# Rotary embedding in a two-block transformer kernel: the exchange of halves by SBUF-to-SBUF transfers in place of a permutation product

**Trace summary.** How to read it: one execution, slowest core, us unless ns; L and a number is a source line. 1 busy time by engine, 2 the same in 40 slices (tenths; PEclk the granted TensorE clock), 3 DMA queues, 4 the chain that set the end, 5 groups by cost and what they waited for, 6 DMA issues and landing times.

```text
span 2459.2 us, 43898 instructions
## 1 busy us (share of the span) xinstructions
PE 2323.3 (94%) x18460; PEld 1971.4 (80%) x18460; DVE 1498.7 (61%) x2471; ACT 967.3 (39%) x1650; POOL 76.4 (3%) x148
## 2 busy tenths in 40 slices
PE   8999999999999989877779999999999999999998
PEld 7789889888888766677657888888888887778997
DVE  5656667755577667766556655566654444675654
ACT  2354246522322567442335423223422322455442
POOL 0000000000010000000000000000000000000000
PEclk9999999999999999887999999999999999999999
DMA  8325635344455210000003344455344344213653
GB/s 310 111 86 189 205 103 189 108 149 146 139 198 194 98 65 21 2 4 21 4 34 124 123 143 148 142 182 170 115 151 154 131 167 159 69 35 133 220 182 136
DMA packets 55923, 311.04 MB, mean 126 GB/s; under 512 B 5936, under 2 KB 9392, under 8 KB 28080
## 3 DMA queue, kind: packets, MB, share of 16 engines
q1 hardware_dynamic: 32944, 224.75, 26.5%
q0 software_dynamic: 20736, 75.51, 9.3%
q10 hardware_dynamic: 2048, 7.98, 0.9%
HBM read 307.16 MB, written 1.05 MB: 125 GB/s over the span
## 4 chain that ended last, share of the span: by engine, by line
PE 80%; DVE 11%; ACT 5%; issue 3%; DMA 1%; DVEq 0%; ACTq 0%; SPq 0%
PE bank L1719 16%; PE bank L1726 16%; PE bank L1722 16%; PE bank L1530 6%; PE bank L1814 2%; PE bank L1504 1%; PE bank L1500 1%; PE bank L1497 1%; PE bank L1314 1%; PE bank L1321 1%; PE bank L1317 1%; PE bank L1527 1%; PE bank L1660 1%; PE bank L1390 1%; PE bank L1409 1%
## 5 line engine op out<-in xcount | busy, mean ns | idle before, releaser
L2921 DVE TENSOR_TENSOR w_lo<-ring,w_hi 128x1024 fp32r<-128x1024 f32 (+1 forms) x195 | 232.2, 1192 | 375.4 <-ACT w_hi L2301 375.4
L1719 PE MATMUL bank<-ffn_x_hi,w_hi 128*128 128x512 f32 x984 | 383.0, 389 | 0.0
L1722 PE MATMUL bank<-ffn_x_lo,w_hi 128*128 128x512 f32 x984 | 382.9, 389 | 0.0
L1726 PE MATMUL bank<-ffn_x_hi,w_lo 128*128 128x512 f32 x984 | 382.8, 389 | 0.0
L2301 ACT ACTIVATE w_hi<-ring 128x1024 fp32r<-128x1024 f32 (+1 forms) x195 | 200.2, 1028 | 260.9 <-PE bank L1722 229.9
L2825 DVE SCALAR_TENSOR_TENSOR ms<-mod_rows,c_silu 128x1024 f32<-128x1024 f32 x216 | 263.6, 1220 | 1.9
L1726 PEld LDWEIGHTS bank<-ffn_x_hi,w_lo 128*128 128x128 f32 x984 | 184.7, 188 | 38.7
L1719 PEld LDWEIGHTS bank<-ffn_x_hi,w_hi 128*128 128x128 f32 x984 | 184.7, 188 | 38.3 <-DVE w_lo L2921 0.6
L1722 PEld LDWEIGHTS bank<-ffn_x_lo,w_hi 128*128 128x128 f32 x984 | 184.7, 188 | 38.3
L1719 PE MATMUL bank<-ffn_h_hi,w_hi 128*128 128x512 f32 x484 | 189.1, 391 | 0.0
L1726 PE MATMUL bank<-ffn_h_hi,w_lo 128*128 128x512 f32 x484 | 188.4, 389 | 0.0
(11 more groups left out here) (551 smaller groups left out, 5160.7 us busy)
## 6 DMA issues: line engine op xcount, KB each, us to landing
ring<-in_stream SPq DMA_DIRECT2D x211, 1024.0 KB, 4.9
mod_rows<-in_mod_stream POOLq DMA_DIRECT2D x144, 512.0 KB, 3.9
one_const<-in_one ACTq DMA_DIRECT2D x1, 1665.0 KB, 13.5
mix_const<-in_two ACTq DMA_DIRECT2D x1, 1440.0 KB, 6.6
win_const<-in_win ACTq DMA_DIRECT2D x1, 1216.0 KB, 5.2
x<-in_x SPq DMA_DIRECT2D x4, 256.0 KB, 4.3
c_silu<-in_c SPq DMA_DIRECT2D x1, 1024.0 KB, 13.3
x<-in_x SPq DMA_DIRECT2D x1, 1024.0 KB, 24.6
```

What stands on the lines that cost most here:

```text
L1719: mm = pe.matmul(bank[:, 0:tok], w_high, hi, start=k == 0, stop=False)
L1722: mm = pe.matmul(bank[:, 0:tok], w_high, lo, start=False, stop=False)
L1726: mm = pe.matmul(bank[:, 0:tok], w_low, hi, start=False, stop=last)
L2921: V.tensor_tensor(low[:, 0:h.nk, :], raw_half(h), high[:, 0:h.nk, :].bitcast(F32), ALU.subtract).then_inc(sem("w_split"), 1)
```

**Starting point.**

| | before |
|---|---|
| time, median of 3 | 2462.56 us (2459.82 to 2464.56) |
| time of the profiled execution | 2461.02 us |
| its span | 2459.2 us |
| TensorE products busy | 2323.3 us, 94% |
| VectorE busy | 1498.7 us, 61% |
| ScalarE busy | 967.3 us, 39% |
| chain that ended last | PE 80%, DVE 11%, ACT 5%, issue 3%, DMA 1% |
| granted TensorE clock | 0.978 of full |
| mean DMA rate | 126 GB/s |

**Task.**

```python
def partial_rope(x, positions):          # first block: 64-wide heads "a", 128-wide heads "c"
    rot = x.shape[-1] // ROPE_FRACTION
    half = rot // 2
    ...
    x1 = x[..., :half]
    x2 = x[..., half:rot]
    out = jnp.concatenate([x1 * cos - x2 * sin, x2 * cos + x1 * sin, x[..., rot:]], axis=-1)

def apply_rope(x, cos, sin):             # second block: neighbouring elements are a pair
    xp = x.reshape(*x.shape[:-1], HEAD_DIM_2 // 2, 2)
    x0, x1 = xp[..., 0], xp[..., 1]
    ...
    return jnp.stack([x0 * c - x1 * s, x0 * s + x1 * c], axis=-1).reshape(x.shape)
```

**Modification.** The permutation matrices are gone, the sign is moved into the sin tables, and the partner rows are written to a second tile by transfers from SBUF to SBUF. ScalarE issues them: in the mixers at a new event "turn", one half ahead of "rope"; in the blends at "rope" itself. There are four transfers of 8 partitions for a tile of "a", two of 16 partitions for "c" and two of 64 partitions for the pairs, each with rows of 512 float32. The second tile has two buffers in the mixers and in the window blend, and one in the first blend; ScalarE waits for a finished rope step before it writes a buffer again. VectorE waits for the transfers and works from SBUF.

```diff
-    out["perm_a"], out["freq_a"] = rope_perm(64, 8), rope_freq(64, 8)
-    out["perm_c"], out["freq_c"] = rope_perm(128, 16), rope_freq(128, 16)
+    out["freq_a"], out["freq_c"] = rope_freq(64, 8), rope_freq(128, 16)
...
+def halves_swapped(starts, half):
+    return [(slice(s + a, s + a + half), slice(s + b, s + b + half)) for s in starts for a, b in ((0, half), (half, 0))]
+
+SWAPS = {"a": halves_swapped((0, 64), 8), "c": halves_swapped((0,), 16),
+         "pair": [(slice(0, P, 2), slice(1, P, 2)), (slice(1, P, 2), slice(0, P, 2))]}
+SWAPS["pair_w"] = SWAPS["pair"]
...
-        for what, later in (("rope", 13), ("stat", 10), ("root", 11), ("square", 9)):
+        for what, later in (("turn", 12), ("rope", 13), ("stat", 10), ("root", 11), ("square", 9)):
...
+        turned_a, turned_two = [ph1["turned"][:, k, :] for k in range(2)], [rs2[:, k, :] for k in range(2)]
+        TURNED = {"a": turned_a, "c": turned_a, "pair": [tmp[:, :]], "pair_w": turned_two}
...
 # TensorE, blend
-                        if layer:
-                            b, use = held["q", (8, 9, 0, 1, 2, 3, 4, 5, 6, 7)[i]]
-                            pe.wait_ge(bank_free[b], use + 1)
...
 # TensorE, head_norms
-                    if what == "rope" and steps[i].rope:
-                        bank, full = take_bank()
-                        if steps[i].gain:
-                            pe.wait_ge(sem("qk_normed"), b_n + i + 1)
-                        pe.matmul(bank[:, :], ROPE[steps[i].rope][0], steps[i].flat,
-                                  start=True, stop=True).then_inc(full, 1)
...
 # ScalarE, blend: dense
                         nc.scalar.activation(ph4["q"][:, h.c, :], bank[:, :], ACT.Copy,
                                              scale=1.0 if h.c >= 8 else 0.125).then_inc(free, 1)
+                        wait_read(free)
...
 # ScalarE, head_norms
+                def turn(st, i):
+                    homes = TURNED[st.rope]
+                    if st.gain:
+                        act.wait_ge(sem("qk_normed"), normed + i + 1)
+                    if i >= len(homes):
+                        act.wait_ge(sem("heads_roped"), roped + i - len(homes) + 1)
+                    for to, source in SWAPS[st.rope]:
+                        act.dma_start(homes[i % len(homes)][to, :], st.flat[source, :]).then_inc(sem(f"turned{i % len(homes)}"), 16)
...
+                    if what == "turn" or (what == "rope" and steps[i].tok == TOK):
+                        if steps[i].rope:
+                            turn(steps[i], i)
+                        return
...
 # VectorE, head_norms
-                        bank, free = full_bank()
-                        cos, sin = (... for t in ROPE[st.rope][1:])
-                        link(V.tensor_tensor(chunks(st, tmp[:, :]), chunks(st, bank[:, :]), sin, ALU.mult))
-                        V.tensor_tensor(chunks(st, st.flat), chunks(st, st.flat), cos, ALU.mult).then_inc(free, 1)
-                        wait_read(free)
-                        link(V.tensor_tensor(st.flat, st.flat, tmp[:, :], ALU.add))
+                        b = i % len(TURNED[st.rope])
+                        swapped = TURNED[st.rope][b]
+                        turned[b] += 16 * len(SWAPS[st.rope])
+                        dve.wait_ge(sem(f"turned{b}"), turned[b])
+                        cos, sin = (... for t in ROPE[st.rope])
+                        link(V.tensor_tensor(chunks(st, swapped), chunks(st, swapped), sin, ALU.mult))
+                        link(V.tensor_tensor(chunks(st, st.flat), chunks(st, st.flat), cos, ALU.mult))
+                        link(V.tensor_tensor(st.flat, st.flat, swapped, ALU.add))
```

More of the change, by code:

```diff
@@ L87, in const_tables @@
     out = {"ident": np.eye(P), "ones": np.ones((P, P)), "blk": (idx[:, None] // 64 == idx[None] // 64)}
[L89 to L95, removed]
     def rope_freq(dim, half):
@@ L100, in rope_freq @@
         for h in range(0, P, dim):
-            fr[h:h + half, 0] = inv
+            fr[h:h + half, 0] = -inv
             fr[h + half:h + 2 * half, 0] = inv
         return fr
-    out["perm_a"], out["freq_a"] = rope_perm(64, 8), rope_freq(64, 8)
-    out["perm_c"], out["freq_c"] = rope_perm(128, 16), rope_freq(128, 16)
[L107 to L111, removed]
+    out["freq_a"], out["freq_c"] = rope_freq(64, 8), rope_freq(128, 16)
     row = np.repeat(np.arange(SEQ // 64, dtype=f), 64)
@@ L118, in const_tables @@
         cos[p, :SEQ] = np.cos(ang[:, (p % 64) // 2])
-        sin[p, :SEQ] = np.sin(ang[:, (p % 64) // 2])
+        sin[p, :SEQ] = (-1, 1)[p % 2] * np.sin(ang[:, (p % 64) // 2])
     out["cos2"], out["sin2"] = cos, sin
@@ L165 @@
     "base": ["ident", "ones", "blk"],
-    "one": ["perm_a", "freq_a", "perm_c", "freq_c", "causal", "dilated", "sel"],
-    "two": ["perm_pair", "cos2", "sin2", "wkv_masks", "eye64", "reset"],
-    "win": ["perm_pair", "cos2", "sin2", "window", "sink_q"],
+    "one": ["freq_a", "freq_c", "causal", "dilated", "sel"],
+    "two": ["cos2", "sin2", "wkv_masks", "eye64", "reset"],
+    "win": ["cos2", "sin2", "window", "sink_q"],
 }
 CONST_WIDTH = {
-    "ident": P, "ones": P, "blk": P, "perm_a": P, "freq_a": 1, "perm_c": P, "freq_c": 1,
-    "perm_pair": P, "cos2": TOK, "sin2": TOK, "causal": 4 * SEQ, "dilated": 4 * SEQ,
+    "ident": P, "ones": P, "blk": P, "freq_a": 1, "freq_c": 1,
+    "cos2": TOK, "sin2": TOK, "causal": 4 * SEQ, "dilated": 4 * SEQ,
     "window": 4 * SEQ, "sink_q": SEQ, "sel": 4 * SEQ, "wkv_masks": 2 * N_MASKS * C, "eye64": C, "reset": TOK,
@@ L283, in mixer_order @@
             yield "forget", 0
-        for what, later in (("rope", 13), ("stat", 10), ("root", 11), ("square", 9)):
+        for what, later in (("turn", 12), ("rope", 13), ("stat", 10), ("root", 11), ("square", 9)):
             i = (h - later) // 2
-            if h >= later and (h - later) % 2 == 0 and i < (ROPED_STEPS if what == "rope" else HEAD_STEPS)[layer]:
+            if h >= later and (h - later) % 2 == 0 and i < (ROPED_STEPS if what in ("turn", "rope") else HEAD_STEPS)[layer]:
                 yield what, i
@@ L573, in build @@
                 "p": f(3, 512), "pT": f(2, 512), "gate": f(2, SEQ), "products": f(2, TOK)}, stack)
-            ph1.update(phase("one", {"q": f(16, SEQ)}))
+            ph1.update(phase("one", {"q": f(16, SEQ), "turned": f(2, TOK)}))
             ph1.update(phase("one", {"o_hi": first_x, "o_lo": first_x}))
@@ L768, in build @@
                      [ph3["v"][:, m, :] for m in range(4)] + [ph3["lora"][:, m, :] for m in range(3)]
[L769 to L772, removed]
+        ROPE = {"a": (ph1["rope"][:, 0, :], ph1["rope"][:, 1, :]), "c": (ph1["rope"][:, 2, :], ph1["rope"][:, 3, :]),
+                "pair": (c2("cos2"), c2("sin2")), "pair_w": (c4("cos2"), c4("sin2"))}
+        turned_a, turned_two = [ph1["turned"][:, k, :] for k in range(2)], [rs2[:, k, :] for k in range(2)]
+        TURNED = {"a": turned_a, "c": turned_a, "pair": [tmp[:, :]], "pair_w": turned_two}
         def mask_of(table, t, parts, k0, k1):
@@ L993, in _ @@
         def _(pool):
+            pool.memset(ph1["turned"][:], 0.0).then_inc(sem("turned_clear"), 1)
             pool.wait_ge(sem("x_in3"), 16)
@@ L1377, in head_norms @@
                 b_sq = tally("qk_squares", sum(st.gain is not None for st in steps))
-                b_n = tally("qk_normed", sum(st.rope is not None and st.gain is not None for st in steps))
                 def step(what, i):
@@ L2359, in head_norms @@
             def head_norms(steps, ready=None):
+                roped = tally("heads_roped", sum(st.rope is not None for st in steps))
+                normed = tally("qk_normed", sum(st.rope is not None and st.gain is not None for st in steps))
+                def turn(st, i):
[6 more added lines that the diff above has]
+                        act.dma_start(homes[i % len(homes)][to, :], st.flat[source, :]).then_inc(sem(f"turned{i % len(homes)}"), 16)
                 def step(what, i):
-                    if what == "rope" and steps[i].rope:
-                        turns.next()
+                    if what == "turn" or (what == "rope" and steps[i].tok == TOK):
+                        if steps[i].rope:
+                            turn(steps[i], i)
+                        return
                     if not steps[i].gain:
@@ L2538, in mixer @@
                     elif what != "products":
+                        if what == "turn" and layer == 0 and i == 0:
+                            act.wait_ge(sem("turned_clear"), 1)
                         norms(what, i)
@@ L3169, in barrier @@
                 dve.wait_ge(sem("stage_done"), 3 * stage_no[0])
+            turned = [0, 0]
             def head_norms(steps):
@@ L3186, in step @@
                     elif what == "rope" and st.rope:
-                        bank, free = full_bank()
-                        cos, sin = (t[:, 0:st.tok].unsqueeze(1).broadcast_to([P, TOK // st.tok, st.tok]) for t in ROPE[st.rope][1:])
```

(12 more changed lines are left out.)

**After the run.** New time over old: 1.0117, so slower.

| | before | after |
|---|---|---|
| time, median | 2463.31 us (2459.82 to 2464.56, 4 runs) | 2490.26 us (2488.92 to 2493.82, 4 runs) |
| ratio to before | | 1.0117, 95% interval 1.0102 to 1.0132 |
| span of the profiled execution | 2459.2 us | 2487.4 us |
| TensorE products busy | 2323.3 us | 2318.0 us |
| granted TensorE clock | 0.978 | 0.971 |

The kernel became 27 us slower; 2453.5 us was forecast. The page of the kernel after shows less work for TensorE and a chain that has moved off it: PE from 80% to 74%, DMA from 1% to 3%.

The account below looks back on a forecast made before the run. TensorE was taken to set the pace where the change acts. Of at most 24 us of removed products, the mixers kept -9, the window blend -1 and the first blend +1: -9 us, giving 2453.5 us, range 2439 to 2469.

Parts of the forecast that it names:

- What bounds the window blend, and the price of a product: Window blend: TensorE sets the pace; each exchange product costs 0.88 us, and ten are removed there, 9 us.
- The latency of a transfer, 2.5 to 3 us: All 62 added transfers: estimated time to land for 8 to 64 rows of 2 KB, in VectorE's order.
- the 9 us are given back; I count -1: Window blend: transfers issued where used add their latency, two halves take 6.4 us each as before; net -1 us.
- L is hidden and 10.6 us should come off: Both mixers: transfers issued one half, about 3.6 us, early; twelve products at 0.88 us come off, 9 us kept.
- the products' 24 us: Whole kernel: 27 exchange products removed, 12 in mixers, 5 in first blend, 10 in window blend; at most 24 us.
- The first blend, +1: First blend: 4.4 us saved on products meet five added waits of 1 to 1.5 us; net +1 us.
- The way to the slower side: Transfers queue behind 1 MB weight tiles, fifteen blend steps lose 2 us each, mixers gain 6; about 2475 us; slower 0.16.

**Why the prediction was wrong.**

The prediction was 2453.5 us, 9 us faster; the kernel took 2490.26 us, 27 us slower, outside its range of 2439 to 2469. The main cause is the place at which ScalarE issues the transfers in the window blend: with that place moved, and nothing else, the kernel took 2462.12 us. The first mixer, with four transfers per tile, lost another 8.5 us.

**What bounds the window blend, and the price of a product: right.** TensorE was said to set the pace, at 0.88 us for each exchange product, 9 us for the ten of the window blend. With the transfers issued one half earlier the stage took 147.3 us instead of 156.0 before: 8.7 us.

**The latency of a transfer, 2.5 to 3 us: right in the window blend, too small in the first mixer.** From the issue to VectorE's first operation the trace shows 2.6 to 2.7 us at nine of the ten tiles of the window blend, and 4.4 us at one. The Trainium skill, "DMA: Bandwidth & Descriptors", section "Anatomy of one DMA — SWDGE (gpsimd) path", gives about 2.0 us of fixed time for one transfer that GpSimd issues; these were issued by ScalarE, in twos, and took somewhat more than that.

**The window blend, "the 9 us are given back; I count -1": this is the step that failed, and it holds the main cause of the result.** The sum took the path from the end of a half to the low part of the next weights. Its terms as named add up to 4.1 us and the latency, not 4.4, but the trace has 4.35, as there are gaps between them. Where no attention pairs stand behind the rope step the sum came out: two halves together took 12.68 us in the kernel before and after alike. But the rope step also stands ahead of VectorE's work on the attention pairs, which TensorE waits for; where pairs are interleaved, TensorE waited up to 4 us per half for rescaled rows, 17.0 us in all beside 2.2 before, and rope steps followed each other at 14.5 to 16.1 us instead of 12.3. TensorE's idle time in the stage grew by 18.1 us (6.7 to 24.8), and the 8.8 us of exchange products that were gone were used up by products that ran slower, at a granted clock of 0.94 instead of 1.00. The stage took 174.3 us instead of 156.0. And "issue and use have one place" was read from the source and then taken as given: the tile to be exchanged had been copied out a whole half earlier (5.4 us at the first tile), so nothing but the order of ScalarE's events put the issue behind the copy of the next half. With that issue moved to the tile's own copy, and nothing else changed, the kernel took 28 us less. One change of place is worth the whole measured loss; the transfers in this stage are then cheaper than the products, by the 8.7 us above.

**The mixers, "L is hidden and 10.6 us should come off" (L is the latency of a transfer): wrong in sign for the first, and by its gain for the second.** The estimate gave every tile one latency. The first mixer's tiles need four transfers each, issued one behind another in 2.6 to 3.3 us of ScalarE's order. The first set was there 7.7 us after its first issue, beside a moving weight tile, and the next three after 4.4, 4.0 and 4.0 us, all more than the half of 3.6 us kept for it. VectorE stood waiting, and ScalarE, whose next issue needs a tile that VectorE normalises behind its rope step, stood with it. The mixer lost 8.5 us: TensorE was idle 4.5 us longer, and its products took 4.0 us more though four were gone, at a clock of 0.95 instead of 1.00. With the issue in the window blend moved, and one of the four transfers alone in the first mixer, the mixer took 139.0 us instead of 146.5, and the whole kernel 2453.09 us instead of 2462.12. The second mixer, with two transfers per tile, took 219.6 us instead of 218.6. The Trainium skill, "DMA: Bandwidth & Descriptors", section "Issuing engines are not separate DMA queues", says that the time on the sequencer to start a transfer is usually small beside the transfer; here one issue took 0.5 to 1.3 us, and four took longer than the 2.3 us from issue to use of a single transfer, so the measurement decides.

**How much of the products' 24 us can be had: too much was counted in the mixers and the first blend.** With the exchange left out altogether, transfers too, the kernel took 2447.78 us, 15 us less than before and not 24. The window blend gave its 9, the mixers 6 of 10.6, the first blend none of its 4.4.

**The first blend, +1: near in size, not by its terms.** TensorE's waits for low parts grew by 8.5 us, from 3.3 to 11.8, where 5 to 7.5 were expected, and the blend's own stretch grew by 3.1 us. But the stretch from the second mixer to the window blend, which has the recurrence in it, took 1702.8 us instead of 1703.4: a gain or a loss of 3 us in this blend did not reach the end, with the transfers or with no exchange at all.

**The way to the slower side** was put at 2475 us, by transfers that queue behind weight tiles and take 5 us. Its own terms, fifteen blend steps at 2 us and 6 us off in the mixers, add up to about 2487 us. That is near the measured time, but by another way: such a queue is part of what the first mixer shows, while in the window blend the latency stayed at 2.6 us and the order did the harm.

**The clock** had no term in the sum. In the window blend it fell from 1.00 to 0.94 once TensorE had idle times. With products that nobody reads done ahead of five of its waits it was 0.98, and the stretch from the fifth rope step to the tenth took 67.5 us instead of 72.0, the whole stage 172.5 instead of 174.3. So the clock made up a small part of the 18 us. It follows the waits: with the early issue, which takes the waits away, it was 1.00 through the whole stage.

Open: the first mixer's loss is tied to the number of transfers, but not split between their issue, their landing beside the weight tile and the clock; with products put back in both mixers the median fell by 4 us in runs that scatter by 10. Transfers issued by another engine were not tried.

**What to carry to other kernels.**

In this kernel a pair of transfers in place of a product cost nothing where it was issued as soon as its source was written, and its whole latency where it was issued at the step that uses it: look in the trace for the source's own copy, not for the step. Before such a latency is weighed against one consumer, follow everything that stands behind the waiting step in that engine's order. Count transfers, not bytes: each takes its place in the issuing engine's order. And where a change leaves TensorE idle, look at the granted clock of the stretch too: a part of the loss can stand in products that run slower.

**What was not expected of the hardware.**

In the window blend each issue of an SBUF-to-SBUF transfer of 64 partitions held ScalarE's queue for 0.47 to 0.62 us, and in the mixers it was held for 0.51 to 1.28 us, 0.63 in the median, by each with 8 or 16 partitions. So here a transfer of 16 KB cost the issuer no less than one of 128 KB.

```profile
L2358 ACTq DMA_DIRECT2D one_turned<-one_q x32: 514/626/1281, 68.6 to 361.5; - x32
```

```profile
L2358 ACTq DMA_DIRECT2D rs<-win_q x20: 472/545/622, 2126.8 to 2227.8; - x20
```

TensorE, with a granted clock of 1.00 through the whole window blend before, had 0.66 in one stretch of 15 us of the changed kernel (2220 to 2235 us), with some 3 us of idle time in each half ahead of it; of its two levels, 1.2 and 2.4 GHz, it was at the lower for about two thirds of that stretch.
